# Sixteen fixed places for a mixture-of-experts weight ring, and LN2 rows spread by TensorE

## What was changed

The ring gets 16 places. A gate or up unit always lies in the place of its own number; the eight down units go into places 2, 4, 6, 7, 9, 11, 13 and 14 once the gate or up unit there is used. The four added places lie in `work`, so smaller tiles move: `XT`, the selections, and one shared tile `mix` for the intermediate rows. LN1's and LN2's row tiles leave `work`; `g2`'s broadcast is issued after LN1's rows are done. Two small transfers bring LN2's gain and bias as 32 rows of 128, and after the last step TensorE spreads them over the partitions into the eight banks, from which VectorE reads them in 16 operations of 512 columns. `gain_add` multiplies in the bank.

```diff
-DEEP = 12
+DEEP = 16
+SHARE = (2, 4, 6, 7, 9, 11, 13, 14)
...
-        XT = part(work, 0, KT, CAP)
-        hs = part(work, 2048, 2, BANK)
-        hh = part(work, 3072, 2, BANK)
-        lng = part(work, 4096, D)
-        lnb = part(work, 6144, D)
+        XT = part(work, 8192, KT, CAP)
+        lng = part(arena, 4096, D)
+        lnb = part(arena, 6144, D)
+        mix = arena[:, 8192:10240]
...
-            if sl < SLOTS + 2:
-                return hT[:, KT // 2 * (sl - SLOTS):KT // 2 * (sl - SLOTS + 1), :].rearrange("p k t -> p (k t)")
-            return late[:, UNIT * (sl - SLOTS - 2):UNIT * (sl - SLOTS - 1)]
+            if sl < SLOTS + 4:
+                return work[:, UNIT * (sl - SLOTS):UNIT * (sl - SLOTS + 1)]
+            if sl < SLOTS + 6:
+                half = sl - SLOTS - 4
+                return hT[:, KT // 2 * half:KT // 2 * (half + 1), :].rearrange("p k t -> p (k t)")
+            return late[:, UNIT * (sl - SLOTS - 6):UNIT * (sl - SLOTS - 5)]
...
+        def slot_of(i):
+
+            return i if i < 16 else SHARE[i - 16]
+
+        def last_in(i):
+
+            return 16 + SHARE.index(i) if i in SHARE else i
...
-                    if first and i < SLOTS:
+                    if i >= 16:
+                        sp.wait_ge(used, t * STEP_UNITS + (PE_UNITS + SHARE[i - 16] + 1))
+                    elif not first:
+                        sp.wait_ge(used, t * STEP_UNITS + (PE_UNITS + last_in(i) - STEP_UNITS + 1))
+                    elif i < SLOTS:
                         sp.wait_ge(used, PE_UNITS + i - SLOTS + 1)
-                    elif first and i == SLOTS:
-                        sp.wait_ge(lg_ps, 2)
-                    elif first and i == SLOTS + 2:
+                    elif i == SLOTS:
+                        sp.wait_ge(h2_rdy, 2)
+                    elif i == SLOTS + 4:
+                        sp.wait_ge(lgT_ps, 2)
+                    elif i == SLOTS + 6:
                         sp.wait_ge(g2_row, 32)
-                    elif not first or i >= DEEP:
-                        sp.wait_ge(used, t * STEP_UNITS + (PE_UNITS + i - DEEP + 1))
-                    sp.dma_start(dst, src).then_inc(slot[sl], 16)
+                    sp.dma_start(buffer(slot_of(i)), src).then_inc(slot[slot_of(i)], 16)
...
-            broadcast(g2b, 3, g2_in)
...
+            act.wait_ge(places_rdy, 1)
+            act.dma_start(ln2_rows[0:KT, :], r128(ln2_g[0])).then_inc(s_ln2, 16)
+            act.dma_start(ln2_rows[KT:2 * KT, :], r128(ln2_b[0])).then_inc(s_ln2, 16)
             act.wait_ge(x1_rdy, 2)
-            act.dma_start(lng, ln2_g[0].partition_broadcast(P)).then_inc(s_ln2, 16)
-            act.dma_start(lnb, ln2_b[0].partition_broadcast(P)).then_inc(s_ln2, 16)
+            broadcast(g2b, 3, g2_in)
...
+            pe.wait_ge(added, 1)
+            pe.wait_ge(s_ln2, 32)
+            for b in (0, 4, 1, 5, 2, 6, 3, 7):
+                for i in range(4):
+                    r = KT * (b // 4) + 4 * (b % 4) + i
+                    last = mm(ps[b][:, i * P:(i + 1) * P], ident[0:2 * KT, r:r + 1].broadcast_to([2 * KT, P]), ln2_rows,
+                              start=True, stop=True)
+                last.then_inc(ln2_ps, 1)
...
-                        v.tensor_tensor(gained[j % 4], ps[j][:, :], g2b[:, g, q * BANK:(q + 1) * BANK],
-                                        ALU.mult).then_inc(st_add, 1)
+                        v.tensor_tensor(ps[j][:, :], ps[j][:, :], g2b[:, g, q * BANK:(q + 1) * BANK],
+                                        ALU.mult).then_inc(st_gain, 1)
...
-                        v.tensor_tensor(xres[:, g, cs], gained[(j - 1) % 4], xres[:, g, cs], ALU.add)
+                        dve.wait_ge(st_gain, t * 8 + (j))
+                        v.tensor_tensor(xres[:, g, cs], ps[j - 1][:, :], xres[:, g, cs], ALU.add).then_inc(st_add, 1)
...
-                for hf in range(2):
-                    cs = slice(hf * D // 2, (hf + 1) * D // 2)
-                    link(v.scalar_tensor_tensor(xres[:, g, cs], xres[:, g, cs], small[:, 36 + 2 * g:37 + 2 * g], lng[:, cs],
+                for q in range(NQ):
+                    cs = slice(q * BANK, (q + 1) * BANK)
+                    dve.wait_ge(ln2_ps, 2 * q + 1)
+                    link(v.scalar_tensor_tensor(xres[:, g, cs], xres[:, g, cs], small[:, 36 + 2 * g:37 + 2 * g], ps[q][:, :],
                                                 ALU.subtract, ALU.mult))
```

More of the change, by code:

```diff
@@ L68 @@
 NSTEP = NE + MAX_EXTRA
+NPAIR = (NSTEP + 1) // 2
 C_ID, C_INCF, C_RESTF, C_INCB, C_RESTB, C_BEFORE, C_ONES, C_IOTA, C_SEL = [P * i for i in range(9)]
@@ L113, in hybrid_step @@
         quarters = sb("quarters", [P, NE])
-        steps = sb("steps", [P, 5, NSTEP + 1], I32)
+        steps = sb("steps", [P, 5, NSTEP + 2], I32)
         def part(t, at, *dims):
@@ L170, in hybrid_step @@
         B2b = part(work, 4096, G, D)
-        XT = part(work, 0, KT, CAP)
-        hs = part(work, 2048, 2, BANK)
-        hh = part(work, 3072, 2, BANK)
-        lng = part(work, 4096, D)
-        lnb = part(work, 6144, D)
+        XT = part(work, 8192, KT, CAP)
+        lng = part(arena, 4096, D)
+        lnb = part(arena, 6144, D)
+        mix = arena[:, 8192:10240]
+        hs = mix[:, 0:1024].rearrange("p (a b) -> p a b", a=2)
+        ups = mix[:, 512:1024]
+        gate32 = mix[:, 1024:1280]
+        hTs = mix[:, 1280:1536].rearrange("p (c s) -> p c s", c=4)
+        hT8 = mix[:, 1024:2048].rearrange("p (c s) -> p c s", c=FT)
+        yf = mix
         junk = part(work, 8192, BANK)
@@ L179, in hybrid_step @@
         wr_pairs = late[:, UNIT + 1792 - NE:UNIT + 1792 + KT * NE]
-        hT8 = part(work, 8192, FT, P)
-        hTs = part(work, 8192, 4, 2 * ONE)
-        places = part(work, 9216, 4 * P)
+        wsel = part(work, 10240, G, CAP)
         fold = part(work, 10496, TWO)
-        sel = part(work, 9728, G, CAP)
-        wsel = part(work, 9984, G, CAP)
-        wselT = part(work, 10240, G, P)
+        wselT = sb("wselT", [P, G, P])
         ident = const[:, C_ID:C_ID + P]
@@ L190, in hybrid_step @@
         rest = [const[:, C_RESTF:C_RESTF + P], const[:, C_RESTB:C_RESTB + P]]
+        places = const[:, C_INCF:C_INCF + 4 * P]
+        sel = const[:, C_BEFORE:C_BEFORE + G * P].rearrange("p (g s) -> p g s", g=G)
+        ln2_rows = const[0:2 * KT, C_IOTA:C_IOTA + P]
         before = const[:, C_BEFORE:C_BEFORE + P]
@@ L241, in hybrid_step @@
         dch, ach = sem("dve_chain"), sem("act_chain")
-        st_sel, st_gath, st_wTp, st_wN, st_xv, st_cmb, st_add = [sem(n) for n in (
-            "step_selected", "step_gather_ps", "step_wT_ps", "step_wT", "step_x", "step_combine_ps", "step_added")]
+        st_sel, st_gath, st_wTp, st_wN, st_xv, st_cmb, st_add, st_gain = [sem(n) for n in (
+            "step_selected", "step_gather_ps", "step_wT_ps", "step_wT", "step_x", "step_combine_ps", "step_added", "step_gained")]
         bk_a, bk_v, bk_hTp, bk_hT, bk_y = [sem(n) for n in (
             "block_gate", "block_up", "block_hT_ps", "block_hT", "block_y")]
-        places_rdy, g2_row, g2_in = [sem(n) for n in ("places_ready", "g2_rows_kept", "g2_broadcast")]
+        places_rdy, g2_row, g2_in, g2q_in, ln2_ps = [sem(n) for n in (
+            "places_ready", "g2_rows_kept", "g2_broadcast", "g2_quarters_in", "ln2_ps")]
         x1_rdy, added, t_var, t_sd, out_s = [sem(n) for n in (
@@ L336, in expert @@
                 for i in range(STEP_UNITS):
-                    sl = i % DEEP
                     r = i // 2
                     if i < 16:
-                        w = w_e_gate if i % 2 == 0 else w_e_up
-                        src = w[0, e, r * 256:(r + 1) * 256, :].rearrange("(p i) n -> p (i n)", i=2)
-                        dst = buffer(sl)
+                        stack = w_e_gate if i % 2 == 0 else w_e_up
+                        src = stack[0, e, r * 256:(r + 1) * 256, :].rearrange("(p i) n -> p (i n)", i=2)
                     else:
                         src = w_e_down[0, e, (i - 16) * P:(i - 15) * P, :]
-                        dst = buffer(sl)
-                    if first and i < SLOTS:
-                        sp.wait_ge(used, PE_UNITS + i - SLOTS + 1)
-                    elif first and i == SLOTS:
-                        sp.wait_ge(lg_ps, 2)
-                    elif first and i == SLOTS + 2:
+                    if i >= 16:
[3 more added lines that the diff above has]
+                    elif i < SLOTS:
+                        sp.wait_ge(used, PE_UNITS + i - SLOTS + 1)
+                    elif i == SLOTS:
[3 more added lines that the diff above has]
+                    elif i == SLOTS + 6:
                         sp.wait_ge(g2_row, 32)
-                    elif not first or i >= DEEP:
-                        sp.wait_ge(used, t * STEP_UNITS + (PE_UNITS + i - DEEP + 1))
-                    sp.dma_start(dst, src).then_inc(slot[sl], 16)
+                    sp.dma_start(buffer(slot_of(i)), src).then_inc(slot[slot_of(i)], 16)
             for t in range(NE):
@@ L590, in _ @@
```

(102 more changed lines are left out.)

3 lines of the change are left out of this document (removed).

## What the kernel has to compute

```python
def _layer(x, cond, ...):
    mod = (cond @ w_mod + b_mod)[:, None, :]
    sh1, sc1, g1, sh2, sc2, g2 = jnp.split(mod, 6, axis=-1)
    m, s_f, s_b = _mixer(x * (1 + sc1) + sh1, s0_f, s0_b, *mixer_w)
    x = _layernorm(DEEPNORM_ALPHA * x + g1 * m, ln1_g, ln1_b)
    f = _moe(x * (1 + sc2) + sh2, *moe_w)          # best group of 4, then top 2 experts in it
    x = _layernorm(DEEPNORM_ALPHA * x + g2 * f, ln2_g, ln2_b)
    return x, s_f, s_b

# inside _moe, for the tokens xb that chose expert e
hb = jax.nn.silu(xb @ w_g[e]) * (xb @ w_u[e])      # (n, 2048) @ (2048, 1024), twice
out = (hb @ w_d[e]) * wt[:, None]                  # (n, 1024) @ (1024, 2048)
```

## The kernel as it stood

| | before |
|---|---|
| time, median of 3 | 1621.63 us |
| profiled execution, own time | 1624.06 us |
| its span | 1622.2 us |
| PE busy, share of the span | 1379.9 us, 85% |
| DVE busy | 548.0 us, 34% |
| bytes moved by DMA | 584.56 MB, mean 360 GB/s |
| steps of each form: `one`, `two`, `four` | 11, 3, 2 |
| first expert matmul, last expert weight landed | 610.9 us, 1592.8 us |

### One profiled run, no edit

The page is one execution under the profiler, slowest core; times in us unless marked ns, Lnnn a source line. Parts: engine busy times, 40 slices in busy tenths (PEclk is TensorE's granted clock), DMA queues, the critical chain, the costliest instruction groups (busy, mean ns, idle before and its releaser), DMA issues.

```text
span 1622.2 us, 16946 instructions
## 1 busy us (share of the span) xinstructions
PE 1379.9 (85%) x6692; PEld 605.7 (37%) x6693; DVE 548.0 (34%) x927; ACT 127.4 (8%) x201; POOL 73.9 (5%) x22
## 2 busy tenths in 40 slices
PE   4999999998899967698677698887999776999973
PEld 2334444344444444243133143233453231444421
DVE  2014399952365255213120120231113211202315
ACT  0000202013200000001000000000001000000000
POOL 1000000340000007000000000000000000000000
PEclk8889999999999977899797889998999887999977
DMA  9999777654998499999999999999977999995993
GB/s 369 384 391 330 271 291 279 258 179 156 403 389 352 148 397 403 419 423 423 425 423 424 424 423 424 423 423 425 423 299 299 423 424 423 424 422 213 402 423 157
DMA packets 107267, 584.56 MB, mean 360 GB/s; under 512 B 13875, under 2 KB 16139, under 8 KB 47964
## 3 DMA queue, kind: packets, MB, share of 16 engines
q1 hardware_dynamic: 96640, 562.07, 85.9%
q10 hardware_dynamic: 10588, 21.98, 3.6%
HBM read 580.80 MB, written 3.21 MB: 360 GB/s over the span
## 4 chain that ended last, share of the span: by engine, by line
PE 54%; DMA 34%; DVE 4%; issue 4%; POOL 1%; SPq 1%; ACT 1%; ACTq 1%; DVEq 0%; POOLq 0%
PE bank L721 19%; DMA late<-in_w_e_down_dram 16%; PE bank L1040 12%; DMA late<-in_w_e_up_dram 8%; PE bank L1053 7%; DMA ring<-in_w_e_gate_dram 4%; PE bank L974 3%; PE bank L1017 3%; DMA ring<-in_w_e_up_dram 3%; DMA ring<-in_w_mod_dram 2%; PE bank L656 1%; PE bank L1080 1%; PE bank L1114 1%; PE bank L676 1%; PE bank L707 1%
## 5 line engine op out<-in xcount | busy, mean ns | idle before, releaser
L1040 PE MATMUL bank<-ring,work 128*32 128x512 f32 (+2 forms) x1536 | 321.4, 701 | 93.4 <-DMA ring<-in_w_e_up_dram 35.6
L721 PE MATMUL bank<-ring,hT 128*128 128x512 f32 x768 | 341.1, 604 | 3.8 <-ACT hT L434 2.3
L721 PEld LDWEIGHTS bank<-ring,hT 128*128 128x128 f32 x768 | 147.2, 194 | 191.1 <-issue 188.3
L1040 PEld LDWEIGHTS bank<-ring,work 128*32 128x32 f32 (+2 forms) x1536 | 84.6, 132 | 308.9 <-issue 163.8
L1017 PEld LDWEIGHTS bank<-work,arena 128*128 128x128 f32 x1088 | 135.3, 206 | 24.3 <-issue 19.6
L1017 PE MATMUL bank<-work,arena 128*128 128x128 f32 x1088 | 140.1, 291 | 4.6 <-DVE work L1481 4.6
L1236 DVE SCALAR_TENSOR_TENSOR arena<-work,late,arena 128x256 f32<-128x256 f32 x240 | 95.9, 473 | 0.0
L1053 PE MATMUL bank<-ring,work 128*32 128x512 f32 (+2 forms) x512 | 89.1, 595 | 0.0
L1202 DVE SCALAR_TENSOR_TENSOR work<-ring,late,work 128x2048 f32<-128x2048 f32 x30 | 69.0, 2345 | 21.4 <-DMA ring<-in_w_mod_dram 21.4
L1528 DVE COPY work<-bank 128x512 f32<-128x512 f32 x11 | 7.6, 692 | 202.1 <-PE bank L1040 202.1
L1493 DVE COPY work<-bank 128x512 f32<-128x512 f32 x68 | 47.0, 691 | 82.0 <-PE bank L1017 82.0
(11 more groups left out here) (252 smaller groups left out, 869.2 us busy)
## 6 DMA issues: line engine op xcount, KB each, us to landing
ring<-in_w_mod_dram SPq DMA_DIRECT2D x96, 1024.0 KB, 9.5
ring<-in_w_e_gate_dram SPq DMA_DIRECT2D x96, 1024.0 KB, 22.2
ring<-in_w_e_up_dram SPq DMA_DIRECT2D x96, 1024.0 KB, 23.7
ring<-in_w_e_down_dram SPq DMA_DIRECT2D x64, 1024.0 KB, 26.0
ring<-in_w_in_dram SPq DMA_DIRECT2D x40, 1024.0 KB, 5.6
hT<-in_w_e_down_dram SPq DMA_DIRECT2D x32, 1024.0 KB, 26.6
late<-in_w_e_down_dram SPq DMA_DIRECT2D x32, 1024.0 KB, 27.2
ring<-in_w_out_dram SPq DMA_DIRECT2D x16, 1024.0 KB, 11.8
```

The source lines that it names most:

```text
L721: last = mm(ps[bank[k]][:, :], hT[:, kt, g * P:(g + 1) * P], ring[:, n % SLOTS, i * 1024 + hf * BANK:i * 1024 + (hf + 1) * BANK], start=(k ...
L1040: last = mm(ps[bank][at:at + rows, :], XT[:, kt, 0:rows], buffer(i % DEEP)[:, k * 1024 + hf * BANK:k * 1024 + (hf + 1) * BANK], start=(i < ...
```

## Measured

The kernel now needs 0.63% less time.

The changed kernel takes 1612.39 us (median of five runs, 1611.33 to 1614.66) against 1621.63 us before (five runs). The ratio is 0.9937, 95% interval 0.9923 to 0.995: faster by 9.2 us, 0.6%. The traced execution has a span of 1610.4 us (1622.2 us before). Its own time is 1612.25 us, close to its median. The traced execution of before, 1624.06 us, lies 2.4 us above its median, so the two traces stand 11.8 us apart, 2.6 us more than the medians.

A forecast was written before the change was run, and what follows sets the result against it. Weight transfers were taken to set the pace from about 580 to 1590 us, with DMA engines full at 424 GB/s. The sum was 1621.6 - 16 - 5.5 + 2 = 1602 us, range 1594 to 1612 us.

The forecast's parts named there:

- 2 us for the tail: Kernel's end: sixteen half-size operations replace eight of 1.28 us and gain_add frees its banks one operation later, costing 2 us.
- Two full-size steps, 16 us won: Expert steps of 128 rows: sixteen places reduce idle DMA time, winning 8 us per step, 16 us for two.
- The replay: Second full-size step's transfers replayed: some 19 us late before; with the change about 11 us lost in all.
- Ordinary steps are not starved: Slower case: shrunken lead at the end of up starves sixteen ordinary steps, 40 us, about 1642 us; chance of slower 0.05.
- Bytes, 5.5 us: Saturated expert stretch: LN2's two broadcasts, 2.1 MB in the second queue, vanish, saving 5.5 us.
- TensorE's row spreading hides behind the statistics: Tail: TensorE's spreading of LN2's rows was claimed to hide behind the statistics; no time of its own was given.

## Afterwards

### Why the prediction was right in direction and 10 us too large

The kernel got faster by 9.2 us (ratio 0.9937) because its sixteen fixed places cut the DMA engines' idle time in the two full-size steps, those of 128 rows, from 36.8 to 23.0 us; counted by the bytes that were not moved, from 46.1 to 29.7 us. This is shown, not argued: with twelve rotating places put back into the changed kernel it took 1626.07 us, 13.7 us more, and the idle time after the pause of some 8 us between an expert's up and down weights came back. With the sixteen places kept, but the down units put into the first eight of them, it took 1639.12 us, with 42.2 us of idle time.

The forecast was 19.5 us: 16 us for these steps, 5.5 us for fewer bytes, less 2 us for the tail. The median of 1612.39 us stands 0.4 us above the forecast's range of 1594 to 1612 us. The two traces are 11.8 us apart, which leaves 7.7 us of the forecast: 3.2 us for a pause in the second step, 2.2 us in the tail, 0.9 us for a later first transfer, 0.6 us of the bytes and 1.2 us that were not assigned, less 0.4 us that the full-size steps won beyond the forecast. The other 2.6 us are the traces' distance from the medians.

- **Two full-size steps, 16 us won.** The forecast replayed the transfers of the one-megabyte weight units through such a step: with sixteen places they stop sooner, at the next step's third unit, but catch up in pairs afterwards. This mechanism was right, down to the third unit: nothing was issued for 14 us ahead of it. The gain is 13.8 us by DMA shares and 16.4 us by bytes, and the second count is the one that lengthens a stretch of given bytes. The replay put the loss after the change at 22 us (23.0 us by shares, 29.7 us by bytes) and that of the kernel before at about 38 us (36.8 and 46.1 us). By bytes each level was 8 us too low, and that the difference came out was in part luck.
- **Ordinary steps are not starved.** This was the way to a slower kernel, and it was nearly right to leave it out: although only ten units can be ahead of TensorE at the end of an expert's up weights, the windows from 760 to 1180 us stay at a DMA share of 1.01. It struck once, in the second step, for 1.9 us of idle time, 3.2 us by bytes. There TensorE began the step 15 us after its predecessor in both kernels, in the first use of the 64-row form, and the transfers reached their limit while it was late. The idle time has no releaser in the trace. The Trainium skill, "Runtime: NRT & Kernel Launch", section "Instruction fetch mechanics", says that a taken branch to a target outside the fetched window stalls on its fetch. A gap of 14.95 us at the first use of a form agrees in kind, but no run here isolates it, and the first use of the 128-row form, at 1138.44 us, came after a gap of only 0.26 us.
- **Bytes, 5.5 us.** Without LN2's two broadcasts the second DMA queue moved 2.08 MB less, 4.9 us at 424 GB/s. How much of it reaches the end is less sure. With the two broadcasts issued again at a point where nothing waits for them in a step, the kernel took 1614.4 us, 2.0 us more by the medians and 3.6 us more in the traces between the first expert transfer and the last weight, because the second step's pause vanished in exchange. So to count every saved byte as saved time was too strong.
- **"TensorE's row spreading hides behind the statistics": this step failed.** TensorE spreads LN2's gain and bias over the partitions while VectorE takes the statistics. The tail cost 4.2 us and not 2 us (33.6 us from the last weight to the end, 29.4 us before). TensorE had been idle for 5.19 us, its granted clock was 0.50, and 64 records of 128 columns took 14.02 us, one every 219 ns, against 6.2 us of statistics. VectorE waited 2.75 us for it. With the spreading begun as each bank came free, those waits vanished, and the kernel took 1610.55 us, 1.8 us less by the medians. The other 1.5 us are the sixteen operations of 0.75 us. The Trainium skill, "TensorE: Matmul & The Clock Gate", section "LDWEIGHTS (loading the stationary operand)", says that a weight load's time goes by its columns and not by its rows. The trace agrees: loads of 128 columns took 184 ns with 32 rows, 187 ns with 64 and 190 ns with 128 (medians, for the matmuls that bring the steps' rows back), and 328 ns with 32 rows in the spreading at half clock. Its formula, 128 columns over 1.2, would be an estimate of 107 ns, well under any of these float32 loads.
- **The measure.** The rows came from an execution 2.4 us above its kernel's median; the traces differ by 11.8 us, the medians by 9.2 us. The first expert transfer came 0.9 us later; over the seven traces it starts between 572.20 and 575.12 us, so nothing is read from that.

What is left together, the fewer bytes, the new tail and the moved tiles, costs more than it brings: with twelve places the changed kernel was 3.4 us slower than the kernel before (ratio 1.0025, 1.0015 to 1.0036). Its trace shows a tail of 34.9 us, 5.5 us longer than before, 0.8 us of idle DMA time at 680 to 700 us and a start 1.2 us later, which lies within the spread of starts, against the 4.9 us of saved bytes; the rest of that sum was not taken apart.

### What to carry to other kernels

A ring is not described by its number of places alone. Replay the order in which places come free through the slowest step and its pause, since the lead at the moment when the consumer stops for longest decides what the transfers lose. Here another choice of the eight shared places, at equal size, was worth 26.7 us, twice the four added places. Count lost transfer time by bytes that were not moved, since with the twelve places put back the engines' busy share showed 10.4 us of a stretch that grew by 13.3 us. When work moves to an engine that has just gone idle, price it by rows at the lower clock and by its count of records, and let it start on each buffer as that comes free. A wait added on an engine that issues transfers also holds that engine's arithmetic: look at what stands behind it in order.

### What was not expected of the hardware

- TensorE's granted clock was 1.00 (of 2.4 GHz) at 1576 to 1582 us, 0.89 in the 4 us without work that followed, and 0.50 (1.2 GHz) in 1586 to 1601 us, though it worked without a gap from 1586.51 us; it did not rise again in those 14 us. There a matmul record of 32 rows and 128 columns came every 219 ns.
- TensorE stood for about 15 us ahead of the second step, the first use of the 64-row form (14.95 us before 677.32 us, 15.09 us in the kernel before), with no releaser in the trace. The first use of the 128-row form has no such gap (0.26 us), so the cause stays open.
- 2.1 MB more in the second queue, 4.9 us at 424 GB/s, moved the median by only 2.0 us and lengthened the traced stretch by 3.6 us, although the DMA share in the windows beside it was 1.01: a pause of the transfers went away in exchange.
